# Summing the squares of x on VectorE instead of GpSimd, and twenty opening matmuls on a tile of ones

## The diff under test

The seven additions of squares move from GpSimd's program into VectorE's, each behind the low halves of the x and weight tiles that TensorE takes next. TensorE's program begins with twenty matmuls of a 128 x 128 float32 tile of ones by itself, into a bank that is written again later; they wait only for the memset of that tile. The items of the first stage are, in order, x0, w0, x1, x2, w1, x3, x4, w2, x5, x6, w3, x7.

```diff
+WARM = 20
...
@@ gpsimd
-            for kt in range(1, KT):
-                pool.wait_ge(squared, kt + 1)
-                if kt > 1:
-                    pool.wait_ge(sq_added, kt - 1)
-                other = prob_buf[0] if kt == 1 else prob_buf[2]
-                pool.tensor_tensor(prob_buf[2], other, prob_buf[kt % 2], ALU.add).then_inc(sq_added, 1)
...
@@ tensor
+            pe.wait_ge(ones_set, 1)
+            for n in range(WARM):
+                pe.matmul(pv[:, 0:P], ones[:], ones[:], start=True, stop=True)
             pe.wait_ge(w_high, 2)
...
@@ vector
-            low_to(12)
+
+            def square_add(kt):
+
+                dve.wait_ge(squared, kt + 1)
+                if kt > 1:
+                    dve.wait_ge(sq_added, kt - 1)
+                other = prob_buf[0] if kt == 1 else prob_buf[2]
+                dve.tensor_tensor(prob_buf[2], other, prob_buf[kt % 2], ALU.add).then_inc(sq_added, 1)
+
+            for kt in range(2, KT):
+                low_to(ITEM_OF_X[kt] + 1 + (kt % 2 == 0))
+                square_add(kt - 1)
+            square_add(KT - 1)
             dve.wait_ge(col_scale, 1)
```

## The program it belongs to

```python
def rms_norm(x, g):
    y = x * lax.rsqrt(jnp.mean(x * x, axis=-1, keepdims=True) + EPS)
    return y * g

h = rms_norm(x, g_mix)
proj = h @ w_in                  # q, k, v of two attentions, forget logits, gates
...                              # stick-breaking and forgetting attention
x = x + (sigmoid(g_a) * (y_sb @ w_o_sb) + sigmoid(g_b) * (y_fx @ w_o_fox)) @ w_out
h = rms_norm(x, g_ffn)
u = causal_depthwise_conv(h @ w_up, conv_w, conv_b)
gate, val = u[..., :D_FF], u[..., D_FF:]
x = x + (silu(gate) * val) @ w_down
```

## Where the time went without the edit

| | before |
|---|---|
| median of 3 runs | 502.31 us |
| span of the profiled execution, slowest core | 500.5 us |
| spans of the 8 cores | 494.4 to 500.5 us |
| PE busy | 467.1 us (93%) |
| DVE busy | 284.8 us (57%) |
| ACT busy | 238.6 us (48%) |
| POOL busy | 45.8 us (9%) |
| HBM read over the span | 73.40 MB |

### One profiled run, no edit

How to read it: one execution, slowest core, us unless ns; L and a number is a source line. 1 busy time by engine, 2 the same in 40 slices (tenths; PEclk the granted TensorE clock), 3 DMA queues, 4 the chain that set the end, 5 groups by cost and what they waited for, 6 DMA issues and landing times. The chain is left out here.

```text
span 500.5 us, 7803 instructions; the slowest of 8 cores (494.4 to 500.5 us)
## 1 busy us (share of the span) xinstructions
PE 467.1 (93%) x3086; PEld 411.6 (82%) x3086; DVE 284.8 (57%) x497; ACT 238.6 (48%) x406; POOL 45.8 (9%) x24
## 2 busy tenths in 40 slices
PE   2998999989897899999999999999999999999995
PEld 1877778878786678799988687898989999999994
DVE  2792344877777768423245363664322386667665
ACT  4850347666565867414145453535303355444453
POOL 1590001010101300101002020000000000000000
PEclk9999999989899999999999999999999999999999
DMA  8853011422020220304005335285399999999991
GB/s 233 269 175 115 2 44 42 151 64 84 1 84 1 86 83 1 85 1 143 28 0 157 96 111 142 70 203 187 119 287 279 329 314 333 323 318 315 321 312 45
DMA packets 21764, 74.47 MB, mean 149 GB/s; under 512 B 2352, under 2 KB 3776, under 8 KB 21728
## 3 DMA queue, kind: packets, MB, share of 16 engines
q1 hardware_dynamic: 20400, 69.45, 44.1%
q10 hardware_dynamic: 1328, 4.52, 3.7%
HBM read 73.40 MB, written 0.56 MB: 148 GB/s over the span
## 5 line engine op out<-in xcount | busy, mean ns | idle before, releaser
L371 POOL TENSOR_TENSOR ring_l<-raw,ring_h 128x1024 fp32r<-128x1024 f32 x10 | 24.2, 2420 | 236.9 <-ACT ring_h L866 236.9
L420 PE MATMUL project<-x_split,ring_h 128*128 128x512 f32 x112 | 45.8, 409 | 0.0
L422 PE MATMUL project<-x_split,ring_l 128*128 128x512 f32 x112 | 44.0, 393 | 0.0
L421 PE MATMUL project<-x_split,ring_h 128*128 128x512 f32 x112 | 43.9, 392 | 0.0
L383 PE MATMUL project<-own_x_scaled,raw 128*128 128x130 f32 x336 | 40.9, 278 | 0.0
L388 PE MATMUL project<-ring_h,x_split 128*128 128x256 f32 (+1 forms) x128 | 38.7, 302 | 1.8 <-DVE ring_l L1235 0.9
L383 PEld LDWEIGHTS project<-own_x_scaled,raw 128*128 128x128 f32 x336 | 39.8, 194 | 0.1
L383 PEld LDWEIGHTS scores<-token_scale,raw 128*128 128x128 f32 x336 | 39.2, 190 | 0.7
L383 PE MATMUL scores<-token_scale,raw 128*128 128x130 f32 x336 | 39.7, 274 | 0.0
L390 PE MATMUL project<-ring_h,x_split 128*128 128x256 f32 (+1 forms) x128 | 37.7, 295 | 0.0
L389 PE MATMUL project<-ring_l,x_split 128*128 128x256 f32 (+1 forms) x128 | 37.7, 295 | 0.0
(11 more groups left out here) (241 smaller groups left out, 1046.7 us busy)
## 6 DMA issues: line engine op xcount, KB each, us to landing
raw<-in_wall SPq DMA_DIRECT2D x105, 512.0 KB, 6.6
attn_out<-in_wall SPq DMA_DIRECT2D x9, 512.0 KB, 7.7
raw<-in_xt SPq DMA_DIRECT2D x8, 512.0 KB, 6.7
cum<-neg_cum_forget ACTq DMA_DIRECT2D x8, 512.0 KB, 4.7
cum<-in_wall SPq DMA_DIRECT2D x8, 512.0 KB, 7.3
prob<-in_xt SPq DMA_DIRECT2D x1, 520.0 KB, 9.4
out<-attn_out ACTq DMA_DIRECT2D x1, 256.0 KB, 2.4
out<-attn_out SPq DMA_DIRECT2D x1, 256.0 KB, 2.1
```

The source lines that it names most:

```text
L371: pool.tensor_tensor(lo, raw[RAW[i]], hi.bitcast(F32), ALU.subtract).then_inc(low_g, 1)
L420: pe.matmul(pjb[c], hi[:, kt, :], xh, start=kt == 0, stop=False)
L421: pe.matmul(pjb[c], hi[:, kt, :], xl, start=False, stop=False)
L422: mm = pe.matmul(pjb[c], lo[:, kt, :], xh, start=False, stop=kt == KT - 1)
```

## Measured

Change in run time: -0.59%.

The kernel takes 499.88 us (median of 20 runs) after the change, 502.68 us before it in as many runs. The ratio is 0.9941 with a 95% interval of 0.9922 to 0.9959: 0.6% faster. By this ratio it is 2.97 us (2.06 to 3.92). In some runs of any kernel one die has a lower granted clock and takes longer; the ratio leaves those out, and on the chip of the experiments they were most, so the experiments are compared by the first stage, which lies ahead of that, and by single cores whose granted clock was above 0.97.

The account below looks back on a forecast made before the run. The prediction took TensorE to bound the first 45 us. Low-half waits of 2.4 us plus 1.8 us for the slow start gave 4.2 us off its chain, mostly reaching the end: 498.4 us, range 496.4 to 501.0.

Parts of the forecast that it names:

- The main cause: First 45 us: GpSimd's adds slow VectorE's low halves; without them a low half should cost 1.28 us throughout.
- TensorE's waits for late low halves: First stage: TensorE stands still 0.90 and 1.38 us, plus slower restarts; removing this returns about 2.4 us.
- The seven adds: VectorE, first stage: adds of about 1.28 us each fit between low halves, which still land just before TensorE asks.
- The way to be slower: First stage: splits and adds chain up; seven adds, 9.0 us, less 1.8 us land on the path: 509.5 us; slower 0.03.
- The warm start: Before 9.65 us: twenty opening multiplies fit in TensorE's dead time and return up to 1.8 us of its slow start.
- Less if TensorE cools again in the gap that follows: Gap after the opening multiplies: if TensorE cools there, less than the 1.8 us is returned.
- Most of it should reach the end: After the first stage: tail weight loads start when buffers come free, so most of 4.2 us reaches the end.

## Looking back

### Why the prediction was right

The prediction was 498.4 us, between 496.4 and 501.0, by taking waits for low halves and a slow start off TensorE in the first 45 us. The kernel measured 499.88 us; by the ratio of the runs it is 2.97 us faster (2.06 to 3.92).

**The main cause: GpSimd no longer adds while VectorE makes the low halves.** Right, and shown by putting the cost back. Before, seven of VectorE's twelve operations of the first stage took over 2 us, up to 3.44 us; after, all nineteen took 1.2 to 1.3 us, and the time from TensorE's first multiply to the column sum (its reduction of the squares over the partitions) fell from 38.1 to 34.2 us, as the median of eight cores. With the change, and GpSimd adding idle tiles beside it, seven of the nineteen operations took over 2 us again, up to 3.47 us, that time grew from 34.2 to 42.8 us, and the kernel took 508.67 us in one run, where the kernel before took 501.96 to 504.45 us. With GpSimd writing an idle tile at the same places instead, nothing was slowed and that time was 33.8 us. The Trainium skill says this in "SBUF — State Buffer", section "Who interferes with whom": a VectorE instruction with two inputs in SBUF contends with a GpSimd instruction that reads SBUF, not with one that only writes it. Both runs agree with it: 3.46 us beside GpSimd's reading of two tiles, 1.22 to 1.28 us while it writes one.

**TensorE's waits for late low halves were priced at 2.4 us.** Right. With the adds moved and no opening matmuls, TensorE's idle time in the stage fell from 2.2 us to nothing and the stage from 38.1 to 35.7 us. The times gave a ratio of 0.993 (0.9863 to 0.9998), two runs against three, which agrees and is too wide to show 2.4 us by itself.

**The seven adds were expected to fit between the low halves, each low half landing just before TensorE asks for it, with tile x3, right behind the first add, the tightest.** Right to about half a microsecond: on the slowest core that low half ends at 21.83 + 1.28 = 23.11 us and its multiply starts at 23.17 us, 0.46 us behind the one before it, where they otherwise start 0.23 us apart. So it came about 0.2 us late. The second weight tile, just ahead of it, cost 0.27 us. The way to be slower was that squares wait for adds and adds for low halves, until all seven adds land on the path. This chain did begin: a square of ScalarE waited 2.13 us for the first add.

```profile
19.69 1.06 ACT L844 ACTIVATE prob<-raw 128x1024 f32<-128x1024 f32 x1 [2.13 <-DVE prob L1401]
```

It did not grow: later low halves ran ahead of TensorE (x4's ended at 25.44 us, 2.0 us before its multiply), and only the last square waited again, 0.41 us.

**The warm start was priced at up to 1.8 us, as a second term of the sum.** The opening matmuls took 7.12 us, between the 4.4 us at full rate and the 8.8 us at half that were forecast, and ended 1.6 us before the first multiply. The size was right, since they took another 35.7 - 34.2 = 1.5 us off the stage once the adds were moved. What the sum does not say is that this term has no value of its own. With the opening matmuls alone the first eighteen multiplies, those of the first x tile, took 4.3 us instead of 6.5, idle time rose from 2.2 to 3.8 us, and the stage stayed at 38.0 us (38.1 before): TensorE reached the same late low halves earlier.

**"Less if TensorE cools again in the gap that follows" happened on some cores.** Eight of the forty cores profiled with opening matmuls took 5.85 to 7.03 us for the first eighteen multiplies; on each of them the granted clock falls to 0.5 between 10.7 and 11.6 us. Between the opening matmuls and the first real one TensorE had been idle for 2.3 to 2.5 us on three of the eight and for 4.5 to 5.4 us on five; on the other thirty-two cores, idle for up to 3.1 us, the first eighteen took 4.3 us. The Trainium skill, in "TensorE: Matmul & The Clock Gate", section "What's actually happening", describes a gate that drops the clock from 2.4 to 1.2 GHz behind idle time; the traces agree with a step of about two, 0.23 us a multiply at full rate and 0.43 us at the slow start.

**"Most of it should reach the end", 4.2 us: this is the step that was off in size.** The stage gives 38.1 - 34.2 = 3.9 us and the two profiled spans differ by 4.5 us, but the timed runs show 2.97 us, with 3.92 us as the upper end of the interval. The rest fits the granted clock. Over all cores whose granted clock was above 0.97 its mean was 0.9945 before, on the chip of the experiments, and with the change 0.9915 in the runs of the result (0.9910 when run again on the chip of the experiments). As an estimate, the time lost to it is (1 - clock) x span: 0.0055 x 498.0 = 2.7 us before, 0.0085 x 495.0 = 4.2 us after, so 1.5 us was given back. Among cores of about the same clock, 0.9915 to 0.9945, the mean span was 498.9 us before (26 cores) and 494.7 us after (57), about the 4.2 us of the prediction. That it comes so close is luck: with the change run again it was 492.7 us (11 cores). With the adds moved alone the clock was 0.9913, so most of the loss does not come from the opening matmuls. The traces show where the clock falls: between 100 and 160 us, in the attention that the change leaves alone, each stretch at 0.5 begins around the end of a wait of 2.3 to 2.4 us of TensorE for VectorE (from 0.4 us before that end to 1.6 us after it). The first such wait is 2.4 us on every core of both kernels; the clock fell behind it on five of eight cores before, and on six and eight in the two profiles with the change. Why more often was not tried and stays open, and that the lower clock explains the rest is argued from these means, not shown by a run.

### What to carry to other kernels

Before giving GpSimd an addition "for free", look at how long VectorE's operations of one form take with and without it beside them; here an add of 2.4 us on GpSimd held an operation of VectorE up by as much as 2.2 us, and doing it on VectorE itself cost 1.2 us. A gain on an engine that then waits for something later is worth nothing until that later thing moves (the opening matmuls alone: 0.1 us of 38.1): price two changes of one chain together, and the second alone. And read the granted clock of every core when a gain that the trace shows in full reaches the timed runs only in part.

### What the runs showed of the hardware

A slow start does not show in the granted clock of these profiles. On the slowest core of before, the stretch from 10 to 15 us reads a clock of 1.00, though only sixteen multiplies run in it, against twenty-three in each of the next two stretches of 5 us. The first lines are TensorE's timeline, the last two the stretches (stretch, its length, busy time and count of PE, PEld, DVE, ACT and POOL, then the granted clock, DMA share and GB/s):

```profile
10.67 1.91 PE L591 MATMUL scores<-ring_h,x_split 128*128 128x512 f32 x4
12.38 1.05 PE L591 MATMUL project<-ring_h,x_split 128*128 128x512 f32 x2
...
10.00:15.00 5.00, 5.00 (x16) 3.92 (x16) 3.33 (x4) 4.31 (x6) 1.17 (x2) 1.00 1.00 314
15.00:20.00 5.00, 5.00 (x23) 4.05 (x22) 3.01 (x3) 3.72 (x6) 3.47 (x2) 1.00 0.87 290
```

Four multiplies take 12.38 - 10.67 = 1.71 us here, 0.43 us each. A fall behind a start at full rate does show: on the eight cores above that lost it the clock reads 0.5.

The opening matmuls speed up on the way: on the slowest core after the change 19 of their records lie in the stretch from 1 to 5 us and 23 in that from 5 to 8 us, again with a clock of 1.00 in both:

```profile
1.00:5.00 4.00, 4.00 (x19) 4.00 (x19) 0.15 (x1) 1.03 (x1) 0.00 (x0) 1.00 0.61 116
5.00:8.00 3.00, 3.00 (x23) 2.92 (x22) 0.00 (x0) 0.88 (x1) 0.00 (x0) 1.00 1.01 326
```

Of two engines in each other's way either can lose. With GpSimd adding beside the change, its adds took 2.42 us where VectorE was idle when they began, and up to 3.45 us where an operation of VectorE was under way:

```profile
31.53 3.45 POOL L369 TENSOR_TENSOR token_scale<-stage,cum 128x1024 f32<-128x1024 f32 x1 [2.25 <-ACT prob L852]
```

The operation of VectorE that was under way then started at 31.48 us and took 1.21 us, its usual time: the later of the two waited.
